# Paged attention of a decoder step with two heads to a work unit and the decay added by VectorE

## The edit

`fox_prep` no longer appends rows to q and k; it turns two heads at a time (64 columns each, so 128 rows) and writes the negated sums of decays to DRAM (`fd`). `fox_prompt` walks 32 units of two heads and one row tile, from the longest row of scores to the shortest. SyncE broadcasts the decays to all partitions; GpSimd adds the causal mask to one 128-column block of them for each unit; VectorE adds decays to scores and takes the extreme in one instruction. The two heads' scores use rows 0 to 63 and 64 to 127, and their value products write partitions 0 to 63 and 64 to 127. The turned probabilities are copied half by ScalarE and half by VectorE, and the gate is applied after its own transpose. The first three sets of pages are asked for in this phase. `fox_sample` puts each pair of heads on 32 of 128 partitions, adds broadcast decays on VectorE in place of the four matmuls, makes value products of 16 rows by 128 columns, splits the copies of keys over ScalarE and VectorE, and keeps five slots of pages. The residual stream, which was read back in `fox_sample`, is read back at the start of `project_back`.

```diff
+            if kept is not None:
+
+                half = KD // 2 * NTOK
+                for q in range(2):
+                    act.dma_start(xT.rearrange("p k t -> p (k t)")[:, q * half:(q + 1) * half],
+                                  kept[:, q * half:(q + 1) * half]).then_inc(x_in[q], 16)
...
+            if kept is not None:
+                for q in range(2):
+                    dve.wait_ge(x_in[q], 16)
...
+            def bar(n):
+                i, qt = n // NT, tile_of(n)
+                if n % NT == 0:
+                    pool.wait_ge(F_in[i % 2], 32 * (i // 2 + 1))
+                else:
+                    pool.wait_ge(decayed, 2 * n)
+                block_ = F[:, i % 2, :, qt * P:(qt + 1) * P]
+                pool.tensor_tensor(block_, block_, bc(mask[:], 1, 2), ALU.add).then_inc(barred, 1)
+            bar(0)
+            bar(1)
+            bar(2)
+            for n in range(U):
+                i, qt = n // NT, tile_of(n)
+                pool.wait_ge(inverted, n + 1)
+                if n >= 2:
+                    pool.wait_ge(gate_turned, n - 1)
+                pool.tensor_tensor(sr[:, n % 2], sog[:, qt, i * P:(i + 1) * P].rearrange("p (q d) -> p q d", q=2),
+                                   bc(ri[:, n, :], 2, DH), ALU.mult).then_inc(gated, 1)
+                if n + 3 < U:
+                    bar(n + 3)
...
+            def score(n):
+                i, qt = n // NT, tile_of(n)
+                L = length(n)
+                if n:
+                    pe.wait_ge(decayed, 2 * n)
                 for c0 in range(0, L, 512):
+                    for q in range(2):
+                        rows = slice(q * DH, (q + 1) * DH)
+                        ins = pe.matmul(S[:, 2 * q + c0 // 512, :w], qk[rows, i, qt * P:(qt + 1) * P],
+                                        qk[rows, turns + i, c0:c0 + w], start=True, stop=True)
+                        if c0 + w == L:
+                            ins.then_inc(scored, 1)
...
+            def turn(n):
+                qt = tile_of(n)
+                for c in range(chunks(n)):
+                    for q in range(2):
+                        if c == 0:
+                            pe.wait_ge(expd, 2 * n + q + 1)
+                        if chunks_to(n) + c:
+                            pe.wait_ge((copied_a, copied_b)[q], chunks_to(n) + c)
+                        for kt in range(4 * c, min(4 * c + 4, qt + 1)):
+                            mm = pe.transpose(psT[:, q, kt % 4 * P:(kt % 4 + 1) * P],
+                                              sc[:, n % 2, q, kt * P:(kt + 1) * P], C["ident"][:])
+                        mm.then_inc(turned, 1)
+
+            def value(n):
+                i, qt = n // NT, tile_of(n)
+                pe.wait_ge(copied_a, chunks_to(n + 1))
+                pe.wait_ge(copied_b, chunks_to(n + 1))
+                if n % 4 == 0 and n:
+                    pe.wait_ge(o_copied, n // 4)
-                    mm = pe.matmul(psO[:, 0:DH], pT[:, u % 2, kt, :], v[:, kt, (i * 2 + hb) * DH:(i * 2 + hb + 1) * DH], start=(kt == 0),
-                                   stop=(kt == qt))
+                    for q in range(2):
+                        rows = slice(q * DH, (q + 1) * DH)
+                        mm = pe.matmul(psO[rows, qt % 4 * P:(qt % 4 + 1) * P],
+                                       v[:, kt, (2 * i + q) * DH:(2 * i + q + 1) * DH], pT[:, q, kt, :],
+                                       start=(kt == 0), stop=(kt == qt))
                 mm.then_inc(valued, 1)
...
+            score(0)
+            score(1)
+            for n in range(U):
+                turn(n)
+                if n + 2 < U:
+                    score(n + 2)
+                value(n)
+                turn_gate(n)
...
+            def exp(n, q):
+                L = length(n)
+                act.wait_ge(decayed, 2 * n + q + 1)
+                act.activation(sc[:, n % 2, q, :L], sc[:, n % 2, q, :L], ACT.Exp, bias=mx[:, n, q:q + 1], scale=-1.0,
+                               accum_out=rs[:, n, q:q + 1]).then_inc(expd, 1)
...
+            def decay(n, q):
+                i, L = n // NT, length(n)
+                if n % NT == 0 and q == 0:
+                    dve.wait_ge(F_in[i % 2], 32 * (i // 2 + 1))
+                if n >= 2 and q == 0:
+                    dve.wait_ge(turned, 2 * chunks_to(n - 1))
+                dve.wait_ge(scored, 2 * n + q + 1)
+                dve.wait_ge(barred, n + 1)
+                dve.tensor_tensor_reduce(sc[:, n % 2, q, :L],
+                                         S[:, 2 * q:2 * q + 2, :].rearrange("p c x -> p (c x)")[:, :L],
+                                         F[:, i % 2, q, :L], -1.0, 3.0e38, ALU.add, ALU.min,
+                                         accum_out=mx[:, n, q:q + 1]).then_inc(decayed, 1)
...
+            for n in range(U):
+                for c in range(chunks(n)):
+                    copy_probs(n, c)
+                if n + 2 < U:
+                    for q in range(2):
+                        decay(n + 2, q)
+                if n + 1 < U:
+                    invert(n + 1)
+                if n % 4 == 0 and n:
+                    gate_out(n // 4 - 1)
...
+                n, c, m = i * 8 + u, u // 4, u % 4
                 if m == 0:
-                    pe.wait_ge(k_in[i % 2][c], 16 * HALF * (i // 2 + 1))
-                if n >= RING:
-                    pe.wait_ge(k_copied, n - RING + 1)
+                    landed(pe, 2 * i, c)
+                if n >= 2:
+                    pe.wait_ge((k_even, k_odd)[n % 2], n // 2)
                 for g in range(HALF):
-                    mm = pe.transpose(PS[:, 5 + n % RING, g * P:(g + 1) * P],
-                                      kp[:, i % 2, c * HALF + g, m * P:(m + 1) * P], ident[:])
+                    mm = pe.transpose(PS[:, 5 + n % 2, g * P:(g + 1) * P],
+                                      keys(i)[:, c * HALF + g, m * P:(m + 1) * P], ident[:])
                 mm.then_inc(k_turned, 1)
...
-                pe.matmul(S[:, PAST:], lhsT, F[:, PAST:], start=False, stop=True).then_inc(scored, 1)
+                    mm = pe.matmul(PS[32 * m:32 * m + 32, c, :], qx[:, i, m, :], kT[:, 4 * c + m, :], start=True,
+                                   stop=True)
+                mm.then_inc(k_used, 1)
+                if c:
+                    for m in range(4):
+                        mm = pe.matmul(PS[32 * m:32 * m + 32, 2, 0:TS], qx[:, i, m, :], kTs[:, m, i * TS:(i + 1) * TS],
+                                       start=True, stop=True)
+                    mm.then_inc(scored, 1)
...
+                for g in range(NPG + 1):
+                    for m in range(4):
+                        src = values_of(i)[:, g, m * P:(m + 1) * P] if g < NPG else vn[:, i % 2, m * P:(m + 1) * P]
+                        mm = pe.matmul(O[32 * m:32 * m + MR], pT[:, g, m, :], src, start=(g == 0), stop=(g == NPG))
+                mm.then_inc(valued, 1)
...
+            for i in seqs:
+                nxt = i + 1 < NB
+                if nxt:
+                    for u in range(4):
+                        turn_keys(i + 1, u)
+                turn_probs(i)
+                if nxt:
+                    for u in range(4, 6):
+                        turn_keys(i + 1, u)
+                    score(i + 1, 0)
+                values(i)
+                if nxt:
+                    for u in range(6, 8):
+                        turn_keys(i + 1, u)
+                    score(i + 1, 1)
+                collect(i)
+
+        def copy_keys(eng, copy, i, u):
+
+            n = i * 8 + u
+            eng.wait_ge(k_turned, n + 1)
+            if i:
+                eng.wait_ge(k_used, 2 * (i - 1) + u // 4 + 1)
+            copy(kT[:, u, :], PS[:, 5 + n % 2, :]).then_inc((k_even, k_odd)[n % 2], 1)
+
...
+            def decay(i):
+                dve.wait_ge(scored, i + 1)
+                if i:
+                    dve.wait_ge(p_turned, i)
+                dve.tensor_tensor_reduce(sc[:], S, F[:, i, :], -1.0, 3.0e38, ALU.add, ALU.min,
+                                         accum_out=mx[:, i:i + 1]).then_inc(maxed, 1)
```

More of the change, by code:

```diff
@@ L705, in project_back @@
         m_high, m_low = ph.sem("m_high"), ph.sem("m_low")
+        x_in = [ph.sem(f"x_in{q}") for q in range(2)]
         block = ph.block()
@@ L1257, in _ @@
                     sp.dma_start(flf[SEQ:], lf[:NS, NT, :]).then_inc(lf_out, 16)
+                    sp.wait_ge(F_done, 1)
+                    sp.dma_start(fd.rearrange("h (n k) -> (h n) k", k=P), FT[:]).then_inc(F_out, 16)
+            sp.wait_ge(F_out, 16)
             sp.wait_ge(fv_out, 16)
@@ L1323, in _, with turn @@
         def _(pe):
[L1324 to L1327, removed]
+            def turn(i):
+                r = rows_of(i)
                 pe.wait_ge(scaled, i + 1)
-                if i == 1:
-                    pe.wait_ge(F_done, 1)
                 if i >= 2:
                     pe.wait_ge(stored, i - 1)
[L1333 to L1339, removed]
```

(273 more changed lines are left out.)

385 lines of the change are left out of this document (122 added, 263 removed).

## What the kernel has to compute

```python
Fk = jnp.cumsum(logf, axis=1).transpose(0, 2, 1)
s = jnp.einsum('bqhd,bkhd->bhqk', qi, k) * Dh ** -0.5
s = s + Fq[..., :, None] - Fk[..., None, :]
s = jnp.where(kpos[None, :] <= qpos[:, None], s, -jnp.inf)
p = jax.nn.softmax(s, axis=-1)
o = jnp.einsum('bhqk,bkhd->bqhd', p, v)      # then o * sigmoid(og)
```

## Baseline

| what | us |
|---|---|
| median of 3 runs (4427.86 to 4439.33) | 4428.03 |
| span of the profiled execution | 4393.3 |
| busy in it: TensorE (PE) | 3858.2 |
| VectorE (DVE) | 2228.7 |
| GpSimd (POOL) | 1229.2 |
| ScalarE (ACT) | 940.1 |

### Its profile

The page is one execution under the profiler, slowest core; times in us unless marked ns, Lnnn a source line. Parts: engine busy times, 40 slices in busy tenths (PEclk is TensorE's granted clock), DMA queues, the critical chain, the costliest instruction groups (busy, mean ns, idle before and its releaser), DMA issues. The chain is left out here.

```text
span 4393.3 us, 64529 instructions
## 1 busy us (share of the span) xinstructions
PE 3858.2 (88%) x23932; PEld 3576.1 (81%) x23932; DVE 2228.7 (51%) x4008; ACT 940.1 (21%) x1746; POOL 1229.2 (28%) x930
## 2 busy tenths in 40 slices
PE   8997688857989889999999799867886889999997
PEld 8997477746753489999999699766785879999996
DVE  3254688433220226655556566327764166565654
ACT  2000333125332211111111222113442021111112
POOL 4221233222000123323332133214443243333331
PEclk9999788767689899999999899887886989999998
DMA  5244211022026211111110122222214121111111
GB/s 176 82 154 165 64 54 26 5 85 72 1 86 205 77 38 53 50 36 53 33 53 24 32 94 92 84 72 64 73 37 106 38 58 34 54 37 53 33 43 49
DMA packets 365848, 290.63 MB, mean 66 GB/s; under 512 B 100831, under 2 KB 326175, under 8 KB 365333
## 3 DMA queue, kind: packets, MB, share of 16 engines
q1 hardware_dynamic: 317624, 231.15, 18.1%
q10 hardware_dynamic: 48060, 57.33, 3.8%
HBM read 216.39 MB, written 73.99 MB: 66 GB/s over the span
## 5 line engine op out<-in xcount | busy, mean ns | idle before, releaser
L982 PE MATMUL fup_acc<-ffn_high,fup_wh 128*128 128x364 f32 (+1 forms) x2112 | 699.8, 331 | 46.8 <-POOL fup_wl L906 42.5
L983 PE MATMUL fup_acc<-ffn_low,fup_wh 128*128 128x364 f32 (+1 forms) x2112 | 698.5, 331 | 0.0
L984 PE MATMUL fup_acc<-ffn_high,fup_wl 128*128 128x364 f32 (+1 forms) x2112 | 696.1, 330 | 0.0
L982 PEld LDWEIGHTS fup_acc<-ffn_high,fup_wh 128*128 128x128 f32 x2112 | 400.4, 190 | 48.9 <-POOL fup_wl L906 41.3
L1163 DVE TENSOR_TENSOR trunk_xT<-fup_dn,trunk_xT 128x364 f32<-128x364 f32 x528 | 282.7, 535 | 255.1 <-PE fup_dn L1014 255.1
L983 PEld LDWEIGHTS fup_acc<-ffn_low,fup_wh 128*128 128x128 f32 x2112 | 400.8, 190 | 0.0
L984 PEld LDWEIGHTS fup_acc<-ffn_high,fup_wl 128*128 128x128 f32 x2112 | 400.5, 190 | 0.0
L1012 PE MATMUL fup_dn<-fup_gh,fup_dh 128*128 128x364 f32 (+1 forms) x1056 | 346.9, 328 | 0.0
L1013 PE MATMUL fup_dn<-fup_gl,fup_dh 128*128 128x364 f32 (+1 forms) x1056 | 345.9, 328 | 0.0
L1014 PE MATMUL fup_dn<-fup_gh,fup_dl 128*128 128x364 f32 (+1 forms) x1056 | 345.4, 327 | 0.0
L335 PE MATMUL p_acc<-p_wh,even_in_high 128*128 128x296 f32 (+1 forms) x936 | 281.4, 301 | 10.5 <-DVE even_in_low L374 7.9
(11 more groups left out here) (718 smaller groups left out, 8459.2 us busy)
## 6 DMA issues: line engine op xcount, KB each, us to landing
fup_ws<-in_ffn_w_up SPq DMA_DIRECT2D x88, 512.0 KB, 3.9
fup_ds<-in_ffn_w_down SPq DMA_DIRECT2D x22, 1024.0 KB, 5.9
fs_kp<-in_cache_fox_k SPq DMA_DIRECT2D x64, 256.0 KB, 2.9
fs_vp<-in_cache_fox_v SPq DMA_DIRECT2D x64, 256.0 KB
ev<-p_o ACTq DMA_DIRECT2D x104, 148.0 KB, 1.8
p_ws<-in_ev_w_in SPq DMA_DIRECT2D x12, 1184.0 KB, 6.9
qkv<-gqkv_conv ACTq DMA_DIRECT2D x24, 544.0 KB, 2.7
gqkv_ws<-in_od_w_in SPq DMA_DIRECT2D x24, 512.0 KB, 4.1
```

What stands on the lines that cost most here:

```text
L982: pe.matmul(ps, wh[:, b, k], xh[:, k, c0:c0 + w_], start=(k == 0), stop=False)
L983: pe.matmul(ps, wh[:, b, k], xl[:, k, c0:c0 + w_], start=False, stop=False)
L984: mm = pe.matmul(ps, wl[:, b, k], xh[:, k, c0:c0 + w_], start=False, stop=(k == KD - 1))
```

## Measured

Change in run time: -3.4%.

4273.57 us, median of 4 runs (4269.67 to 4274.75), against 4427.94 us (4387.18 to 4439.33): ratio 0.966, 95% interval 0.962 to 0.971, so 3.4% faster. The two profiled executions differ by less, 4393.3 to 4273.0 us, 120 us instead of 154: the traced execution of the kernel before was one of its shorter ones. The other 34 us lie in the spread of the kernel before.

A forecast was written before the change was run, and what follows sets the result against it. The prediction took TensorE to bound both changed phases. Its terms, 50 + 67 - 8 + 8 - 5 = 112 us less, gave 4316 us, range 4260 to 4380.

The forecast's parts named there:

- The terms: Whole kernel: prompt 50, sequences 67, decays' delay -8, preparation 8, residual -5, together 112 us less.
- the prompt phase: Prompt phase: 32 units of two heads at 6 us make 190 us, 50 us less.
- the sequences: Sample phase: 18 us for each sequence instead of 26.4, 67 us less in all.
- the start of the sample phase: Sample phase: the decays' way through DRAM delays the first sequence by about 8 us.
- the preparation: Preparation of q and k: a quarter of its full transposes, worth 8 us.
- the residual: Projection: reading the residual back there costs about 5 us.
- the forecast's 5 us at full clock: Prompt phase: a pair unit, a chain with decays, exponential, copies and handovers, estimated at 5 us at full clock.
- its allowance for a lower clock: Prompt phase: a pair unit takes 6 us at the granted clock, against 5 at full clock.
- 2.9 were forecast with overlap: Prompt phase: TensorE's products for a pair unit need about 2.9 us if two heads overlap, 4.8 if not.
- the floor: Sample sequence: eight pages are asked for in 8.04 us, so 16 pages cost 16 us and bound it.
- 12 and 19: Sample sequence: scores, keys, probabilities and values need about 12 us overlapped, 19 unoverlapped.
- The feared case: Both phases: no overlap, TensorE's clock halves, pair unit 8 us, sequence 27, time 4455 us; chance of slower 0.07.

The follow-up runs named there:

- another experiment: Prompt phase's products ordered all of one head, then all of the other (scores and values), against the kernel after: 4279.08 us, 5.5 more.

## Looking back

### Why the prediction was right, and where its steps were off

**The main cause: products of different heads overlap in TensorE's array.** The change was forecast to take the kernel to 4316 us, on the ground that TensorE bounds both phases; it takes 4273.6. With the two heads of the prompt phase kept from overlapping, and the same instructions on every engine, the kernel took 4301.9 us instead of 4246.3; with the four column groups of the sample phase kept from it, 4302.3 instead of 4246.3. So each is worth about 56 us (both measured on a variant in which the decays of the third pair of heads are asked for earlier, itself 172 us faster than the kernel before beside it). In the traces the prompt phase grew from 166 to 219 us and the eight sequences from 115 to 168, 53 each. Both at once was not run; if the two add up, they are 112 of the 172 us. Eight 512-column instructions of the sample phase take 0.86 us in place of eight steps of 0.43. The Trainium skill ("TensorEngine Tiling (Array Packing)", Key Properties) states that different tiles can load weights and multiply in parallel; the trace agrees, with two row halves and with four column groups.

**The sum: near, and partly by luck.** The terms were to give 112 us, and the two traces differ by 120, but terms missed both ways: the prompt phase gave 7 us more than forecast and the sequences 29 more, while the start of the sample phase, the preparation and the residual came out 19 worse, and 9 were lost outside these terms. The medians differ by 154 us; the other 34 lie in the spread of the kernel before, which no run explains.

**The prompt phase: right total, wrong terms.** It was to fall by 50 us, from 6 us for each unit of two heads and one row tile; it fell by 57 in the traces. With the third pair's decays asked for earlier, a round of eight such units took 39 us, 4.9 us each, at 0.96 of full clock: the forecast's 5 us at full clock held, and its allowance for a lower clock was too much. Inside the 5 us it was luck in part: TensorE was busy 4.0 us a unit, where 2.9 were forecast with overlap, and waits and handovers left 0.9 where 2.1 were forecast. What filled the gap between 5 and 6 us was a wait that the sum did not have: VectorE stood 9.5 us for the first broadcast of decays and 24.8 us for the third pair's, which was queued behind 64 gathers. Asking for it ahead of them took the kernel to 4246.3 us, 27 less. The causal mask on GpSimd (0.73 us for a unit) did not hold VectorE: its only waits on GpSimd, two with 34.3 us in all, were these broadcasts.

**The granted clock is part of what the kernel before paid.** Its four rounds of two heads took 65.6, 79.2, 48.3 and 52.8 us for the same work (start:end, length, busy time of PE, PEld, DVE, ACT, POOL, then PEclk, the granted clock as a share of full, DMA share, GB/s):

```profile
1027.80:1093.40 65.60, 62.16 (x290) 47.55 (x291) 17.77 (x48) 22.76 (x51) 0.00 (x0) 0.68 0.07 5
1093.40:1172.60 79.20, 77.54 (x291) 58.90 (x291) 17.79 (x48) 23.17 (x51) 0.00 (x0) 0.54 0.01 1
1172.60:1220.90 48.30, 43.38 (x290) 33.38 (x288) 17.76 (x48) 23.04 (x50) 0.00 (x0) 1.00 0.01 1
1220.90:1273.70 52.80, 47.87 (x288) 37.20 (x287) 17.77 (x48) 23.07 (x50) 0.00 (x0) 0.89 0.00 1
```

The clock has two levels here, 1.00 (2.4 GHz) and 0.50 (1.2 GHz), and a value between is a mean of both; from 1120 to 1150 us TensorE was busy all of the 30 us and yet at 0.50. Four rounds at full clock would be 193 us of the 246, and four new ones of 39 are 156: 37 us of the phase's gain are seen at full clock, 53 lie in the old phase's lower clock, and the two waits of 34 us in all took back the rest (37 + 53 - 34 = 56, an estimate). The new rounds without overlap took 52.0 and 51.8 us at 0.90 and 0.87, as the old round at 0.89 took 52.8: without overlap the new layout is no faster. Why the old phase was granted less was not tried, nor whether that also makes its times spread over 4380 to 4439 us.

**The sample phase: the page loads were counted for all eight sequences.** 18 us a sequence were forecast, with 16 us for its 16 page loads as the floor; the kernel took 112/8 = 14. The price of the loads held: SyncE asked for the last ten of the sixteen sets of eight pages one behind the other, 9.0 us a set, with hardly a wait for a free buffer among them, so its queue was asking for pages through 89 of the 112 us. The number was wrong: three sets come during the prompt phase, and three more are asked for before the first decay is there, so that ten were left. The forecast had added the loads to each sequence as if none were ahead. TensorE waited only 12.1 us for key pages. Its own work came out near the forecast, 10.4 us a sequence with overlap and 18.4 without, against 12 and 19. Without overlap SyncE paused 15.5 us between sets for buffers that TensorE still held, and TensorE was busy 147 of 168 us. Whether faster page loads would now gain time was not tried.

**The start of the sample phase: mis-sized.** The decays' way through DRAM was to cost 8 us; 30 us became 49, 19 more. GpSimd waits 25.8 us for the broadcast. With the page loads held back until it had landed, that wait was 18.5 us and the whole kernel 8 us slower (4281.8), as the pages were then late: some 7 us of the wait come from the page loads.

**Small terms.** The preparation of q and k was to give 8 us, for a quarter of its full transposes; the trace has half of them, 64 in place of 128, and from its first load to the first score it went from 58.5 to 55.9 us. Reading the residual back before the projection was to cost 5; TensorE's pause there went from 11.5 to 19.3 us. The first weights, asked for right after the residual, were used 14 us after they were asked for instead of 4; that the residual's load holds them up was not tried alone.

**The way it could have been slower.** The feared case was products that do not overlap and a clock that falls to half as TensorE waits more. Even without overlap in one of the phases the kernel was 2.3 to 2.4% faster than before (with the third pair's decays asked for earlier). In the prompt phase TensorE's busy share fell from 94 to 70%, and its clock rose from 0.74 to 0.86; in the eight sequences it fell from 0.94 to 0.84, not to half.

### What to carry to other kernels

Where a product uses half the rows or a quarter of the columns of the array, put independent products on the other parts and issue them next to each other; then check in the timeline that the step from one group to the next is shorter than the sum, and undo it for the whole phase to know its worth. An edit that only reorders may undo less than it says: look at the busy time of each line. Once the products overlap, look for what sets the pace next: here SyncE asked for pages one behind the other through 89 of the 112 us of the eight sequences. Before crediting a helper engine with a wait, follow what it waited for: here a broadcast behind 64 small gathers in one queue cost 27 us, and hid 12 us of another experiment's loss.

### What was not expected of the hardware

TensorE started instructions ahead of earlier ones. With the four groups' page scores put on one column group, six later instructions on free groups started at 1304.18 us, ahead of the last score instruction at 1304.60. So the order of issue alone did not keep products apart: with all of one head's score chunks ahead of the other's they still overlapped (47.9 and 48.6 us of busy time), and only putting both heads on the same rows ended it (88.1 us). With all of one head's value products first, 4 or 8 instructions still overlapped, but 28 took 2.89 us instead of 1.75; how far ahead TensorE looks was not measured.

Four column groups gave four times, 0.86 us for 3.4 us of steps, although each fp32 product is two instructions. A broadcast of 2.1 MB from DRAM to 64 partitions in eight requests was waited for 18.5 us after the last request even with no page load beside it.
